# Matmuls of a small table by itself, placed in TensorE's waits in the opening of a three-layer block kernel

## What was changed

A function `keep_warm(ps, n)` is added. It multiplies `cT` by itself n times: the weights are the first 128 of its 256 columns, the moving operand all 256, the result goes to the first 256 columns of a bank that the next group overwrites. It is called in three places:

- in `ada`, after the bank is taken and before the wait for the block's weights: 36 times for the first block and 8 times for each of the next three
- in `ada2`, before the wait for `modp`: 4 times for each of the four blocks
- after the transposes, in the bank of the first projection group: 8 times

Later calls of `ada` and `ada2` have `idle=0` and do as before, but that `ada` takes its bank ahead of the wait for its weights.

```diff
+            def keep_warm(ps, n):
+
+                flat = cT[:, :, :].rearrange("p k v -> p (k v)")
+                for _ in range(n):
+                    mm(ps[:, 0:KC * 32], flat[:, 0:P], flat, True, True)
+
-            def ada(l, blk):
+            def ada(l, blk, idle=0):
+                ps = bank(("adap", l, blk))
+                keep_warm(ps, idle)
                 s = unit(("ada", l, blk))
-                ps = bank(("adap", l, blk))
...
-            def ada2(l, blk):
+            def ada2(l, blk, idle=0):
+                if idle:
+                    keep_warm(bank(("adat", l, blk)), idle)
                 await_next(modp_ready)
...
             for blk in range(4):
-                ada(0, blk)
+                ada(0, blk, (36, 8, 8, 8)[blk])
                 if blk == 0:
                     pe.wait_ge(params_landed, 32)
-                ada2(0, blk)
+                ada2(0, blk, 4)
             for t in ALL:
                 first_turn(t)
+            keep_warm(bank(("kv", 0)), 8)
```

## The computation

```
mod   = silu(c)     @ ada_w[layer] + ada_b[layer]
mod_c = silu(c_ctx) @ ada_w[layer] + ada_b[layer]
sh1, sc1, g1, sh2, sc2, g2 = split(mod, 6)
hx = rms_norm(x,   norm1_g) * (1 + sc1)  + sh1
hc = rms_norm(ctx, norm1_g) * (1 + csc1) + csh1
```

## Baseline

| | |
|---|---|
| median of three runs | 2422.33 us (2421.73 to 2423.0) |
| the profiled execution | 2421.89 us |
| its span, from first to last instruction | 2419.7 us |
| mean granted clock of TensorE | 0.985 |
| TensorE busy | 2285.1 us |
| VectorE, ScalarE busy | 962.9 us, 760.4 us |
| DMA, mean over the span | 249 GB/s |

### Profiler output for the unedited kernel

The page is one execution under the profiler, slowest core; times in us unless marked ns, Lnnn a source line. Parts: engine busy times, 40 slices in busy tenths (PEclk is TensorE's granted clock), DMA queues, the critical chain, the costliest instruction groups (busy, mean ns, idle before and its releaser), DMA issues.

```text
span 2419.7 us, 32446 instructions
## 1 busy us (share of the span) xinstructions
PE 2285.1 (94%) x13390; PEld 1518.7 (63%) x13390; DVE 962.9 (40%) x1594; ACT 760.4 (31%) x1123; POOL 69.4 (3%) x60
## 2 busy tenths in 40 slices
PE   6999899999999999999999899999999999999997
PEld 4944687788888899899898785333333333333332
DVE  4478543444343448666645665111111111111112
ACT  4366442333234433355445751111111111111101
POOL 0000000000000135000000000000000000000000
PEclk8999999999999999999999998999999999999999
DMA  9288135332222331345463259999999999999996
GB/s 349 70 282 241 35 122 194 120 105 105 87 105 70 105 105 36 103 142 186 180 242 115 70 159 382 403 428 428 429 428 429 427 428 429 428 429 428 428 428 290
DMA packets 142483, 603.14 MB, mean 249 GB/s; under 512 B 6720, under 2 KB 52032, under 8 KB 117664
## 3 DMA queue, kind: packets, MB, share of 16 engines
q1 hardware_dynamic: 142368, 601.52, 63.6%
HBM read 600.44 MB, written 1.05 MB: 249 GB/s over the span
## 4 chain that ended last, share of the span: by engine, by line
PE 76%; DMA 12%; ACT 5%; DVE 5%; issue 1%; POOL 0%; SPq 0%; DVEq 0%; ACTq 0%; POOLq 0%
PE bank L1063 74%; DMA arena<-in_w_up 5%; DMA ring<-in_w_up 5%; DMA ring<-in_ada_w 1%; PE bank L1292 1%; ACT arena L2409 1%; ACT w_high L2249 0%; DVE hw_low L2817 0%; ACT arena L2318 0%; ACT wide_p L2306 0%; PE bank L1713 0%; POOL arena L940 0%; DVE arena L2753 0%; DMA ring<-in_ffn_w_up 0%; ACT hw_high L2086 0%
## 5 line engine op out<-in xcount | busy, mean ns | idle before, releaser
L1063 PE MATMUL bank<-arena 128*64 128x512 f32 (+7 forms) x2256 | 440.8, 510 | 38.3 <-ACTq L801 21.7
L1063 PE MATMUL bank<-hT_high,w_split 128*128 128x512 f32 (+1 forms) x1408 | 346.0, 337 | 3.5 <-DVE hT_low L2480 3.5
L1063 PEld LDWEIGHTS bank<-arena 128*64 128x64 f32 (+2 forms) x2256 | 173.1, 155 | 275.1 <-issue 200.3
L1063 PE MATMUL bank<-ring,arena 128*64 128x512 f32 x1152 | 259.8, 599 | 19.2 <-ACT arena L2409 11.8
L1063 PEld LDWEIGHTS bank<-hT_high,w_split 128*128 128x128 f32 x1408 | 242.1, 190 | 35.1 <-issue 3.9
L3193 DVE TENSOR_SCALAR arena<-bank 128x512 f32<-128x512 f32 x32 | 22.1, 692 | 542.6 <-PE bank L1063 542.4
L1063 PE MATMUL bank<-hT_low,w_split 128*128 128x512 f32 (+1 forms) x704 | 236.6, 336 | 0.0
L1063 PEld LDWEIGHTS bank<-ring,arena 128*64 128x64 f32 x1152 | 81.8, 138 | 183.3 <-issue 160.1
L1063 PE MATMUL bank<-freed_w,arena 128*64 128x512 f32 x768 | 170.3, 595 | 6.0 <-ACT arena L2409 5.5
L1063 PEld LDWEIGHTS bank<-hT_low,w_split 128*128 128x128 f32 x704 | 133.7, 190 | 13.6 <-issue 0.2
L1063 PEld LDWEIGHTS bank<-freed_w,arena 128*64 128x64 f32 x768 | 53.4, 137 | 115.9 <-issue 104.2
(11 more groups left out here) (430 smaller groups left out, 4015.3 us busy)
## 6 DMA issues: line engine op xcount, KB each, us to landing
ring<-in_ada_w SPq DMA_DIRECT2D x24, 2048.0 KB, 8.3
ring<-in_w_gate SPq DMA_DIRECT2D x24, 2048.0 KB, 24.4
arena<-in_w_up SPq DMA_DIRECT2D x24, 2048.0 KB, 27.4
ring<-in_w_down SPq DMA_DIRECT2D x24, 2048.0 KB, 28.9
arena<-in_w_down SPq DMA_DIRECT2D x24, 2048.0 KB, 28.0
ring<-in_w_up SPq DMA_DIRECT2D x24, 2048.0 KB, 25.9
arena<-in_w_gate SPq DMA_DIRECT2D x24, 2048.0 KB, 25.1
ring<-in_ffn_w_up SPq DMA_DIRECT2D x42, 1024.0 KB, 7.7
```

What stands on the lines that cost most here:

```text
L1063: return pe.matmul(o, l, r, start=start, stop=stop)
```

## A guess before measuring

TensorE, 94% busy, bounds the kernel, and all hangs on the transposes: first block 21.4 + four blocks 18.0 + three rows of eight 10.3 = 49.7 us, 10.0 later, giving 2432 us; likeliest 2428 to 2437, range 2426 to 2440.

## Timing with the edit

| | before | after |
|---|---|---|
| median of six runs | 2422.70 us | 2432.88 us |
| lowest to highest | 2421.73 to 2427.44 | 2431.73 to 2439.59 |
| profiled execution, its span | 2421.89, 2419.7 | 2431.97, 2429.8 |
| mean granted clock | 0.985 | 0.989 |

A forecast was written before the change was run, and what follows sets the result against it.

The forecast's parts named there:

- The start of the transposes: In the opening, 49.7 us against 39.71, 10.0 us later; everything behind 57.87 us was said to hang on it.
- The row of 36: Ahead of the first block: 15.5 us at high clock plus 2.5 for the low clock, first block at 21.4 us.
- my lower bound of 1.8: Low clock at the start of the added work: 1.8 to 3.4 us lost, 2.5 taken.
- The price of 0.43: Cost in us of one added f32 matmul of 256 columns at 2.4 GHz, twice that at the low level.
- The period: Block to block in the opening: 7.9 us instead of 6.2, with 12 added matmuls in it.
- Later loads hidden: Fourth table and first projection weights are issued later; the weights' delay stays hidden with 5 us to spare.
- The last eight: Ahead of the first projection matmul: 3.44 us, ending some 0.3 us too late for the first tile, but covered.
- the first: Rival: added matmuls so cheap that the opening's waits hold them; transposes at most 2.2 us sooner, 2420 us; 10%.
- the even point of 0.28: Price in us per added matmul at which three block periods just fit before the transposes at 39.71 us.
- The second rival: Clock rises late or never under the added matmuls: 2438 us if late, 2473 if never; 7%.
- The third rival: Truly faster: the first rival's 2.2 us plus a low stretch at 129.6 us gone (2.8): 2417 us; 3%.
- the sum: Whole kernel: +10.0 us, 2432 against the median; later low stretches can come or go, 3 us either way.

The follow-up runs named there:

- run 7: The changed kernel measured once more, nothing altered: 2435.0 us, ratio to before 1.0049.
- run 2: Changed kernel with only the 36 matmuls ahead of the first block, all other added ones dropped: 2427.51 us, ratio to before 1.0009.
- run 10: The version of run 2, with only the first 36, profiled once more: 2426.65 us.
- run 1: Changed kernel with the same 84 added matmuls, but 128 moving columns instead of 256: 2425.07 us, ratio to before 1.0006.
- run 3: Changed kernel with only the eight added matmuls ahead of the first projection matmul: 2422.35 us, ratio to before 0.9999.
- run 5: Changed kernel with counts fitted to the waits (21, 2, 4, 4; 8, 1, 1, 1; 6): 2427.43 us, ratio to before 1.0011.
- run 8: The kernel before, unchanged, profiled a second time: 2427.16 us.

## Looking back

### Why the prediction was right

2432 us was predicted, 2432.88 measured. The mechanism was right: the added work is longer than the waits that it stands in, on an engine that takes it in order. The steps stand at the places named ahead, with small errors that cancel. That the transposes came out to 0.01 us is luck: the row of 36 began 0.1 us and ran 0.5 us under its forecast, and the three rows of eight 0.6 us over it. So is part of the agreement in the total, as executions of before spread from 2420 to 2433 us; against its three profiles the opening comes 9.8 to 10.6 us later.

- The start of the transposes: 49.7 predicted, 49.71 measured; first projection matmul 56.8 and 56.59; gapless stretch 67.9 and 67.87.
- The row of 36: 18.0 us with 2.5 for the low clock predicted, 17.49 measured (3.35 to 20.84). Later rows show 0.45 us per matmul (eight in 3.62, four in 1.83), so the 36 would be 16.3 us at 2.4 GHz and the low clock cost about 1.2 us: under my lower bound of 1.8 in this profile. The same row took 17.42 us in run 7, 17.89 in run 2 and 18.32 in run 10, so the cost of the low clock was 1.1 to 2.0 us, and the 2.5 that I took was too high in all four. The price of 0.43 was 5% low. The Trainium skill's formula for an isolated matmul ("TensorE: Matmul & The Clock Gate", "Back-to-back issue gap") gave an estimate of 0.11 us; the 0.45 here is for f32, which shows as two records of 0.226 us.
- The period: 7.9 predicted, 8.13 measured. Block 1.85 as predicted, four added ones 1.83 for 1.72, eight 3.63 for 3.44, turning matmuls 0.82 for 0.92.
- Later loads hidden, with 5 us to spare: 11 us (table) and 8 us (weights) were to spare, and in run 2 a fourth table issued 5.7 us later landed only 0.3 us later.
- The last eight were forecast to end 0.3 us too late for the first tile. They did not: the first projection matmul follows the start of the transposes by 6.88 us in both profiles. The stretch behind them ran at 1.00 and gained nothing, as forecast: from the transposes to the gapless stretch it is 18.16 us in both.

Of the rivals, the first had its mechanism right: at 0.25 us per matmul, under the even point of 0.28, the loss is gone (run 1). Its ceiling of 2.2 us was too high: I let the weight split be followed directly by VectorE's qx_low, but ScalarE's modulation and high part of the first tile stand between (38.29 to 43.60 us in run 3), which leaves 1.5. For the same reason it holds in one direction only that everything hangs on the start of the transposes: 1.9 to 2.6 us earlier there gave 0.3 to 1.5 us at the opening (runs 2, 3 and 5), as the weights landed at 38.3 to 39.5 us. The second rival didn't occur. The third rival and the sum priced later low stretches at about 3 us; over one kernel's executions they are worth 5 to 7.

### What to carry to other kernels

Filling an engine's wait is free only while the fill is shorter than the wait: take the price of one filler from the start-to-start distance of the same number format and width, multiply by the count, and hold it against the wait at the speed that the engine will then have. A faster clock ahead of a transfer that is late anyway brings the transfer's wait and no time; look first for what lands next (here the projection weights at 38 to 39.5 us). And when versions differ by 0.2%, compare a milestone of the changed stage and the clock behind it, and not the total alone.

### What was not expected of the hardware

The granted clock of the same later code differs between executions of one kernel by up to 17 us of low time, which moves the whole time by 5 to 7 us of 2422. In the opening, too, the same instructions met the clock differently: it rose in the fourth block in one profile of before, and in or just behind the second in the two others, where it fell again ahead of the fourth. Blocks with waits of 0.8 to 1.0 us between them kept the high clock once they had it (run 2), while it fell in a wait of 1.68 us (run 8), and the same blocks ran for 16.8 us at the low level in the earlier trace rows.
